# Even mixer: first chunk's stacks inside the first part, layer norm beside five columns

## The edit

The stacks of chunk 0 are made between the `av`/`ag` products of the last segment, instead of after column 0; every later stack and convolution moves one step forward, so that the means are summed after column 6 in place of column 8, and columns 7 to 11 come behind them. The readers on ScalarE and VectorE are reordered with them, GpSimd centres segment 0 before the other segments, and the reciprocal root of the input norm is taken before the first sigmoid.

```diff
@@ -513,24 +513,28 @@
                     for jj in range(2):
                         j = 2 * g + jj
                         gemm(b, wt, 2 * jj, s, ("av", b, l, s, j), h, hni=2 * l if j == 0 else None)
-                        gemm(b, wt, 2 * jj + 1, s, ("ag", b, l, s, j), h)
                         if s == 0 and j == 0:
                             stat_mm(*((b, 2 * l, LAST[b]) if (b, l) != (1, 0) else (0, 2 * DEPTH, LAST[0])), KC - 1)
+                        gemm(b, wt, 2 * jj + 1, s, ("ag", b, l, s, j), h)
+                        if s == LAST[b] and 0 < j <= len(segs(b)):
+                            stacks(b, l, 0, j - 1)
             if first:
                 ada(0, 4)
                 ada(0, 5)
-            for j in range(4):
-                gated(b, l, 2 * j, stack=j)
-                if j > 0:
-                    squares_sum(b, l, j - 1)
+            conv(b, l, 0)
+            for j in range(3):
+                gated(b, l, 2 * j, stack=j + 1)
+                squares_sum(b, l, j)
                 gated(b, l, 2 * j + 1)
-                conv(b, l, j)
+                conv(b, l, j + 1)
                 if first:
                     ada(0, 6 + j)
-            gated(b, l, 8)
+            gated(b, l, 6)
             squares_sum(b, l, 3)
             means(b, l)
-            for q in range(9, 12):
+            if first:
+                ada(0, 9)
+            for q in range(7, 12):
                 gated(b, l, q)
             if first:
                 ada(0, 10)
@@ -758,6 +762,7 @@
 
         def even(b, l):
             i, keys = 0, []
+            rsqrt(*((b, 2 * l, LAST[b]) if (b, l) != (1, 0) else (0, 2 * DEPTH, LAST[0])))
             for s in segs(b):
                 o, n = span(b, s)
                 for j in range(4):
@@ -769,44 +774,34 @@
                     act.activation(out=tmpw[i % 3][:, 0:n], in_=t[:, 0:n], func=AF.Sigmoid).then_inc(
                         *inc("sg", b, l, s, j))
                     i += 1
-                    if (b, l) == (1, 0):
-                        if s == 0 and j == 0:
-                            rsqrt(0, 2 * DEPTH, LAST[0])
-                        continue
-                    if s == 0 and j == 0:
-                        rsqrt(b, 2 * l, LAST[b])
-                        shift(b, 2 * l, LAST[b], 0, 4)
-                    if s == 0 and j == 1:
-                        shift(b, 2 * l, LAST[b], 4, KC)
+                    if (b, l) != (1, 0) and s == 0 and j < 2:
+                        shift(b, 2 * l, LAST[b], 4 * j, 4 * j + 4)
+                    if s == LAST[b] and 0 < j <= len(segs(b)):
+                        stacked(b, l, 0, j - 1)
+            conv_tail(b, l, 0)
             for s in segs(b):
                 keep_x(b, l, 0, s)
-                stacked(b, l, 0, s)
+                stacked(b, l, 1, s)
             for s in segs(b):
                 tap0(b, l, 0, s)
-            conv_tail(b, l, 0)
-            for s in segs(b):
-                stacked(b, l, 1, s)
+            conv_tail(b, l, 1)
+            for s in segs(b):
+                stacked(b, l, 2, s)
             for s in segs(b):
                 keep_x(b, l, 1, s)
-            conv_tail(b, l, 1)
+            conv_tail(b, l, 2)
             for s in segs(b):
                 tap0(b, l, 1, s)
-                stacked(b, l, 2, s)
-            conv_tail(b, l, 2)
+                stacked(b, l, 3, s)
+            conv_tail(b, l, 3)
             for s in segs(b):
                 keep_x(b, l, 2, s)
-                stacked(b, l, 3, s)
-            for s in segs(b):
-                tap0(b, l, 2, s)
-            conv_tail(b, l, 3)
             for s in segs(b):
                 o, n = span(b, s)
                 t, full = ps.drain(("m1", b, l, s), ("mean", b, l, s))
                 act.wait_ge(*full)
 
                 act.activation(out=mean[:, o:o + n], in_=t[:, 0:n], func=AF.Copy, scale=2.0).then_inc(*inc("mean", b, l, s))
-            for s in segs(b):
-                keep_x(b, l, 3, s)
             for s in segs(b):
                 o, n = span(b, s)
                 act.wait_ge(*at("var", b, l, s))
@@ -816,10 +811,15 @@
                 act.activation(out=rstd[:, o:o + n], in_=rstd[:, o:o + n], func=AF.Exp, scale=-0.5).then_inc(
                     *inc("rstd", b, l, s))
             for s in segs(b):
+                tap0(b, l, 2, s)
+            silu(b, l, 0)
+            for s in segs(b):
+                keep_x(b, l, 3, s)
+            if b == 0:
+                silu(b, l, 1)
+            for s in segs(b):
                 tap0(b, l, 3, s)
-            silu(b, l, 0)
-            for s in range(1, len(segs(b))):
-                silu(b, l, s)
+            silu(b, l, LAST[b])
             out_squares(b, l)
 
         def v_normal(b, l, ti):
@@ -1103,36 +1105,28 @@
             if first:
                 ada(0, 4)
                 ada(0, 5)
-            for s in segs(b):
-                stacked(b, l, 0, s)
+            conv_add(b, l, 0)
+            for s in segs(b):
+                stacked(b, l, 1, s)
             for s in segs(b):
                 short_conv(b, l, 0, s)
-            conv_add(b, l, 0)
+            conv_add(b, l, 1)
             if first:
                 ada(0, 6)
             for s in segs(b):
                 gate_b(b, l, 0, s)
-                stacked(b, l, 1, s)
-            conv_add(b, l, 1)
+                stacked(b, l, 2, s)
+            conv_add(b, l, 2)
             if first:
                 ada(0, 7)
             for s in segs(b):
                 short_conv(b, l, 1, s)
-                stacked(b, l, 2, s)
+                stacked(b, l, 3, s)
             for s in segs(b):
                 gate_b(b, l, 1, s)
-            conv_add(b, l, 2)
+            conv_add(b, l, 3)
             if first:
                 ada(0, 8)
-            for s in segs(b):
-                stacked(b, l, 3, s)
-            for s in segs(b):
-                short_conv(b, l, 2, s)
-            conv_add(b, l, 3)
-            if first:
-                ada(0, 9)
-            for s in segs(b):
-                gate_b(b, l, 2, s)
             for s in segs(b):
                 o, n = span(b, s)
                 m, v = mean[:, o:o + n], rstd[:, o:o + n]
@@ -1143,16 +1137,23 @@
                 dve.wait_ge(*at("sqfree", b, ("ln", l), s, 3))
                 dve.scalar_tensor_tensor(out=v, in0=ps.tiles[NRING + s][:, 0:n], scalar=2.0, in1=v, op0=ALU.mult,
                                          op1=ALU.add).then_inc(*inc("var", b, l, s))
+            if first:
+                ada(0, 9)
+            for s in segs(b):
+                short_conv(b, l, 2, s)
+            for s in segs(b):
+                gate_b(b, l, 2, s)
+            for s in range(LAST[b]):
+                ln_apply(b, l, s)
             for s in segs(b):
                 short_conv(b, l, 3, s)
-            ln_apply(b, l, 0)
-            for s in segs(b):
+            gate_b(b, l, 3, 0)
+            ln_apply(b, l, LAST[b])
+            for s in range(1, len(segs(b))):
                 gate_b(b, l, 3, s)
             if first:
                 ada(0, 10)
                 ada(0, 11)
-            for s in range(1, len(segs(b))):
-                ln_apply(b, l, s)
             out_residual(b, l)
 
         def v_stat(b, l, ti):
@@ -1352,9 +1353,9 @@
                                         compare_op=ALU.is_ge, fill=0.0, base=0, channel_multiplier=-1)
             op.then_inc(*inc("wsT", b, l))
 
-        def centre(b, l):
-
-            for s in segs(b):
+        def centre(b, l, ss):
+
+            for s in ss:
                 o, n = span(b, s)
                 pool.wait_ge(*at("mean", b, l, s))
                 pool.wait_ge(*at("acc", b, l, s, 3))
@@ -1409,9 +1410,12 @@
             if t[0] == "out" and t[2] % 2 == 1 and t[3] == 1:
                 for ti in range(tiles_of(t[1])):
                     v_rstd(t[1], t[2], ti)
+            if W[i - NB][0] == "eb" and W[i - NB][3] == 1:
+
+                centre(*W[i - NB][1:3], [0])
             if W[i - NB][0] == "eb" and W[i - NB][3] == 2:
 
-                centre(*W[i - NB][1:3])
+                centre(*W[i - NB][1:3], range(1, len(segs(W[i - NB][1]))))
             load(i)
```

## What the kernel has to compute

```python
def even_mixer(h, hist_a, hist_b, w_in, conv_a_w, conv_a_b, ln_a_g, ln_a_b, conv_b_w, w_out):
    z = h @ w_in
    a_val, a_gate, b_x, b_b, b_c = jnp.split(
        z, [D_A, 2 * D_A, 2 * D_A + D_B, 2 * D_A + 2 * D_B], axis=-1)
    a = a_val * jax.nn.sigmoid(a_gate)
    a_ext = jnp.concatenate([hist_a, a], axis=1)
    a = causal_dwconv(a_ext, conv_a_w) + conv_a_b
    a = jax.nn.silu(layernorm(a, ln_a_g, ln_a_b))
    bx = b_c * b_x
    b_ext = jnp.concatenate([hist_b, bx], axis=1)
    b = b_b * causal_dwconv(b_ext, conv_b_w)
    y = jnp.concatenate([a, b], axis=-1) @ w_out
    return y, a_ext[:, -(CONV_A - 1):], b_ext[:, -(CONV_B - 1):]
```

## The kernel as it stood

| | before |
|---|---|
| median of three runs | 3304.47 us (3182.51 to 3489.24) |
| profiled execution | 3182.57 us |
| its span, slowest core | 3181.0 us |
| TensorE (PE) busy | 2949.4 us, 93% |
| VectorE (DVE) busy | 1374.0 us, 43% |
| ScalarE (ACT) busy | 1158.9 us, 36% |
| GpSimd (POOL) busy | 230.2 us, 7% |
| mean granted TensorE clock, the eight cores | 0.977 to 0.983 |
| share of TensorE in the chain that ended last | 82% |

### Its profile

How to read it: one execution, slowest core, us unless ns; L and a number is a source line. 1 busy time by engine, 2 the same in 40 slices (tenths; PEclk the granted TensorE clock), 3 DMA queues, 4 the chain that set the end, 5 groups by cost and what they waited for, 6 DMA issues and landing times.

```text
span 3181.0 us, 52494 instructions; the slowest of 8 cores (3173.4 to 3181.0 us)
## 1 busy us (share of the span) xinstructions
PE 2949.4 (93%) x18979; PEld 1545.6 (49%) x19120; DVE 1374.0 (43%) x2545; ACT 1158.9 (36%) x2065; POOL 230.2 (7%) x435
## 2 busy tenths in 40 slices
PE   3889999899999899989999889998999889998997
PEld 1455664556655466545655334444444334443443
DVE  2565415753145642276423454146412454145422
ACT  3455304442045531255323353144313353143411
POOL 1020101000001000010000010010000010010000
PEclk9999999999999999999999999999999999999999
DMA  9556973378631287443337624334343224333441
GB/s 189 94 96 104 143 126 67 54 122 135 111 66 39 48 147 134 86 88 57 69 76 142 122 57 87 72 68 86 69 78 66 51 52 92 71 73 76 78 80 53
DMA packets 53354, 280.27 MB, mean 88 GB/s; under 512 B 7888, under 2 KB 14464, under 8 KB 23920
## 3 DMA queue, kind: packets, MB, share of 16 engines
q0 software_dynamic: 36944, 250.56, 44.9%
q1 hardware_dynamic: 16160, 26.34, 3.3%
HBM read 506.72 MB, written 13.24 MB: 163 GB/s over the span
## 4 chain that ended last, share of the span: by engine, by line
PE 82%; DVE 6%; ACT 5%; issue 4%; DMA 2%; DVEq 0%; POOL 0%; SPq 0%; ACTq 0%; POOLq 0%
PE ps L415 75%; PE ps L375 2%; PE ps L471 2%; DVE tmpn L949 1%; PE ps L448 1%; DMA ring<-w_ada 1%; ACT h L694 1%; ACT vnb L827 1%; PE ps L400 1%; DMA C<-bs 1%; DVE x L978 1%; ACT vraw L837 1%; DVE vraw L1187 1%; ACT L667 0%; DVE x L1271 0%
## 5 line engine op out<-in xcount | busy, mean ns | idle before, releaser
L415 PE MATMUL ps<-h,ring 128*128 128x384 bf16 (+1 forms) x7295 | 1396.8, 350 | 40.8 <-DVE C L1206 17.4
L415 PEld LDWEIGHTS ps<-h,ring 128*128 128x128 bf16 x7360 | 716.0, 98 | 677.1 <-issue 75.7
L415 PE MATMUL ps<-fbuf,wide 128*128 128x384 bf16 (+1 forms) x5076 | 963.8, 347 | 2.4
L415 PEld LDWEIGHTS ps<-fbuf,wide 128*128 128x128 bf16 x5120 | 499.4, 98 | 441.4 <-issue 1.9
L1244 DVE TENSOR_TENSOR fbuf<-tmpw 128x384 bf16<-128x384 f32 (+1 forms) x640 | 396.2, 623 | 507.9 <-ACT tmpw L867 507.9
L662 ACT ACTIVATE sq<-x 128x384 bf16<-128x384 f32 (+1 forms) x344 | 191.0, 561 | 993.3 <-DVE x L978 963.0
L867 ACT ACTIVATE tmpw<-ps 128x384 f32<-128x384 f32 (+1 forms) x640 | 338.7, 532 | 557.3 <-PE ps L415 552.9
L978 DVE SCALAR_TENSOR_TENSOR x<-ps,modsP,x 128x256 f32<-128x256 f32 (+2 forms) x320 | 203.8, 642 | 692.7 <-PE ps L415 692.7
L949 DVE SCALAR_TENSOR_TENSOR tmpn<-x,modsP,rs 128x384 f32<-128x384 f32 (+2 forms) x304 | 180.5, 635 | 76.5 <-ACT rs L670 56.1
L694 ACT ACTIVATE h<-tmpn,modsP 128x512 bf16<-128x512 f32 (+2 forms) x320 | 190.6, 634 | 54.3 <-DVE tmpn L949 52.8
L415 PE MATMUL ps<-mo,ring 128*128 128x384 bf16 (+1 forms) x634 | 138.3, 365 | 34.8 <-ACT mo L755 33.3
(11 more groups left out here) (128 smaller groups left out, 1554.3 us busy)
## 6 DMA issues: line engine op xcount, KB each, us to landing
ring<-w_ff POOLq DMA_DIRECT2D x64, 1024.0 KB, 10.0
wide<-w_ff POOLq DMA_DIRECT2D x64, 1024.0 KB, 10.0
ring<-w_ada POOLq DMA_DIRECT2D x48, 1024.0 KB, 10.7
ring<-w_even POOLq DMA_DIRECT2D x28, 1024.0 KB, 12.1
ring<-w_odd POOLq DMA_DIRECT2D x24, 1024.0 KB, 9.5
x<-x_b POOLq DMA_DIRECT2D x3, 1536.0 KB, 38.2
y_b<-x SPq DMA_DIRECT2D x3, 1536.0 KB, 14.4
xahead<-x_b POOLq DMA_DIRECT2D x4, 1024.0 KB, 7.9
```

The costliest lines, as they stand in the source:

```text
L415: mm = pe.matmul(t[:, 0:n], wt[:, k, oc * 128:(oc + 1) * 128], src[:, k, o:o + n], start=(k == 0), stop=(k == nk - 1))
```

## Timing with the edit

The kernel now needs 0.82% more time.

The changed kernel is slower: 3207.5 to 3209.0 us beside 3182.0 to 3182.5 us, a ratio of 1.0082 (95% interval 1.0053 to 1.0111), or 26 us.

The account below looks back on a forecast made before the run. TensorE, busy 93% of the span, was taken to bound the kernel. Terms of -4, -3 and +3 gave about -4 us on 3182.6 us; the forecast was 3177 us, range 3155 to 3196 us.

Parts of the forecast that it names:

- the cost of GpSimd's centring for VectorE's taps behind the means: Behind the means, GpSimd's centring slows VectorE's taps of column group 2, 1.22 us for one.
- the balance of the first part: First part and convolution 0: about 1 us gained in each of three mixers, 1.5 us lost in each of two.
- the right chain: Behind the means: group 2's work, scaling, SiLU, group 3's work; 28 to 29 us (block 0), 24 us (block 1).
- 20.98 us for the kernel before: Block 0 before the change: chain from the means to the last SiLU, beside 11.86 us of columns.
- 4 us to be given back here: Ahead of the output projection: nothing in block 0, about 2 us in each of two mixers of block 1.
- a table load off the path: First part: a 1.28 us load leaves the path ending the 3.72 us wait; about 1 us each in three mixers.
- convolution 0 straight behind its stacks: Convolution 0 follows its last stacks with no column between: an estimated 1.5 us lost in each of two mixers.
- The strongest way to a slower end: Behind the means, held PSUM banks and late gates stretch the chain 8 us more in each of four mixers: 3210 us.

## Afterwards

### Why the prediction was wrong

The prediction was 3177 us, no change by the 2% bound, from 3155 to 3196 us; the changed kernel took 3208 us, 0.8% more than before and outside the range. Two steps failed: the cost of GpSimd's centring for VectorE's taps behind the means, and the balance of the first part. (The prediction's own sum, 4 us less than 3182.6 us, gives 3178.6 us; for the last 1.6 us it names no term.)

**The main cause.** With the means summed two columns earlier, GpSimd's centring (it subtracts the mean) meets the taps of column group 2 on VectorE (the multiply-and-add steps of the short convolution), which now stand between the variance and the scaling. In three of the four mixers one tap took 7.03, 5.74 or 5.75 us, until the centring batch was over; in the other the taps and the centring took turns, which cost about as much: without the centring's work the four stretches are 5.0 to 6.7 us shorter, this one 5.4 us. With the centring cut to one column a segment the changed kernel fell from 3208 to 3184 us, 22 us by the ratios, and the kernel before by 5 us only; the traces give 22.1 and 5.1 us. So about 17 of the 26 us are this new meeting. The first part costs about 15 us more, and the columns moved under the layer norm give about 8 us back: together 24 of the 26 us.

**The step behind the means.** The prediction named the right chain (group 2's taps and gate, the scaling, SiLU, and then group 3's taps and gate, which hold the projection) and put it at 28 to 29 us in block 0 and 24 us in block 1. It counted from the first matmul behind the means, as its 20.98 us for the kernel before do; these end where the projection starts, which SiLU of the first segment lets go, not the last SiLU. So counted, the chain took 32 and 33 us in block 0 and twice 27 us in block 1. With the centring cut it took 26.6 and 26.3 us, and twice 22.0 us. So the order of the chain was right, and one term was mis-sized: the centring's effect on the taps, which it took as 1.22 us for a tap, the value of a trace in which the taps met only the end of the batch. It had 4 us to be given back here, and 9 us were lost: 13 us off. The trap was to carry over a contended duration without asking how long the two would now overlap.

The Trainium skill, page "SBUF — State Buffer", section "SBUF: two separate sides", says that VectorE and GpSimd share a pair of ports as an exclusive lock, held for a whole instruction. These traces agree in so far as both grow longer where they meet by turns: a tap of 0.48 us takes 1.22 us, and a centring operation of 1.0 us takes 1.2 to 1.3 us. They differ on how long the loser waits: the 7.03 us are as long as seven centring operations of 0.98 us.

**The first part.** The prediction set 3 us of gain (a table load off the path) against 3 us of loss (convolution 0 straight behind its stacks). With this half of the change alone, the early stacks and earlier convolutions with the means left behind column 8, the kernel took 3196.0 us, about 15 us more than before, so this term was wrong by about as much as the other. The saved table load is real, but moving the last statistics matmul ahead of the `ag` product made TensorE wait for the last square (1.44 us in block 0, layer 2), and the wait that was to shrink, 3.72 us there, became three of 4.47 us in all. Convolution 0 waited for its last stacks in one mixer only, for 0.86 us. What was left out altogether:

- The early stacks need `a` while VectorE is still forming it: 13.4 us in 11 waits, of which the first part's own waits for `a` gave back 6.1 us. In nine waits, 8.8 us together, a piece gets one of the five PSUM banks that `av` and `ag` use as well, before VectorE has formed `a` from the `av` product in it. In two, the first piece waits for chunk 0 of `a`, its own input. The longest, 4.17 us, is of this kind: in block 1, layer 0 VectorE makes the tap weights (4.42 us) just before that chunk. Order of time of the changed kernel:

```profile
1769.68 4.42 DVE L999 TENSOR_TENSOR w<-quarter,cwb 128x4096 bf16<-128x4096 bf16 x1
...
1774.12 0.68 DVE L1092 TENSOR_TENSOR aext<-ps,tmpw 128x512 bf16<-128x512 f32 x1
...
1775.05 1.69 PE L448 MATMUL ps<-aext,identb 128*32 128x352 bf16 x24 [4.17 <-DVE aext L1092]
```

- Inside convolution 0 TensorE stood still for 8.4 us on the slowest core (4.4 to 10.6 us on the eight cores), 6.30 us of it at one place of the first mixer, and waited for its own next instructions: each of these gaps ended 0.9 to 1.6 us after a packet of instructions had landed. Before, one gap of 2.8 us stood behind that convolution. With a column put between the early stacks and convolution 0, the first half alone cost 7 us instead of 15 us; the gaps inside the convolution shrank to 0.8 to 6.1 us, and new ones of up to 3.4 us came behind it.

No run removes one of the two alone, so how the 15 us split between the waits for `a`, these gaps and the slower clock after them stays open, and so does why the instructions came late.

**The gain that was there.** Without the centring's work the projection of the changed kernel starts 104.3 us after the means, summed over the four mixers. The same cut in the kernel before gives 82.6 us, to which the two moved columns add 29.8 us. So five columns beside the layer norm do give 8 us back; the new meeting and the first part cost more than that.

The strongest way to a slower end that the prediction named, 3210 us, is near the measured time partly by luck. It put 8 us more on the chain behind the means in each of four mixers, by held banks and late gates. There the chain was 13 us longer than forecast in all, with TensorE held for a bank for 5.86 us at one place; the rest came from the first part, where it expected nothing.

### What to carry to other kernels

When work is pulled under a long chain, list what else runs in that stretch: the columns that filled TensorE's idle time brought their own VectorE work, which met GpSimd's. A duration read under contention holds only for the overlap it was read in. Work that takes its turn in a ring of PSUM banks waits for the reader of the bank filled five turns earlier, so inserting a burst of small pieces into such a ring needs that reader's time, not only the burst's; and work that is done earlier needs its input earlier. A stretch of many short matmuls can also be done before its next instructions have come, a wait that no semaphore shows.

### What the runs showed of the hardware

- Two kinds of meeting between VectorE and GpSimd. In one, they take turns and a tap takes 0.9 to 1.75 us. In the other, one tap of 0.35 to 0.75 us waits for a whole batch of four or eight centring operations (5.74 to 7.03 us). The second was seen, on all eight cores, in three of the changed kernel's four mixers, where a batch began 0.78 us before or 0.25 us after the tap did. It was not seen in the fourth, where the batch began 0.18 us after a tap that took 0.35 us, nor in any mixer when one long batch had been running for 6 us already. Why it is one or the other was not tried.
- TensorE can stand still for want of instructions. In the seven traces all 79 gaps of over 0.6 us in the convolutions that ended without a semaphore ended 0.9 to 1.6 us after a packet of 16384 bytes on TensorE's instruction queue had landed; the longest was 7.4 us.
- TensorE's clock after a wait. The changed kernel by windows (us, busy us of each engine with its number of instructions, granted clock, DMA share, GB/s), the wait of 5.86 us, the matmuls behind it, and a later stretch; the last line, from the kernel before, is eight such matmuls at full speed:

```profile
1040.00:1046.00 6.00, 1.05 (x7) 0.40 (x5) 5.90 (x4) 0.00 (x0) 4.89 (x6) 0.91 0.74 150
1046.90:1049.60 2.70, 2.70 (x8) 1.01 (x8) 2.49 (x6) 0.62 (x1) 0.00 (x0) 0.50 0.02 6
1051.00:1054.00 3.00, 3.00 (x18) 1.66 (x16) 3.00 (x8) 2.72 (x4) 0.00 (x0) 0.87 0.00 0
...
960.03 1.47 PE L415 MATMUL ps<-h,ring 128*128 128x384 bf16 x8
```

  Behind the wait the granted clock is 0.50, the lower level of 1.2 GHz (full speed is 2.4 GHz), and eight matmuls take 2.72 us instead of 1.47 us; so a wait of 5.86 us cost at least 1.25 us more than itself. From 1051 to 1054 us the mean is 0.87, so the clock is back at the upper level within that stretch.
